# A two-layer transformer trunk with expert retrieval: the 45 V rows that VectorE summed go to TensorE

## The edit

Which engine sums a V row is decided in the simulation, at the moment at which ScalarE's work on the row is planned. Before, a row went to VectorE if three or more rows were waiting for TensorE, none was waiting for VectorE and the next slot's rows had not landed. Now every row goes to TensorE. The simulation runs with that, so that the orders of all engines are made anew by the same rules; ScalarE writes a diagonal matrix for each of the 1024 rows.

```diff
         elif key[0] == "r":
             state["r"] += 1
-            by[key[1]] = int(len(rows["pe"]) >= PE_ROWS and len(rows["dve"]) == 0 and state["u"] not in landed)
+            by[key[1]] = 0
             rows["dve" if by[key[1]] else "pe"].append(key[1])
             us = 0.7 if by[key[1]] else 1.0
```

## The program it belongs to

```python
def _peer(h, w_q, sub_keys, u_tab, v_tab):          # per chunk of 128 tokens
    q = (xc @ w_q).reshape(C, PEER_HEADS, 2, PEER_HALF)
    s = jnp.einsum('thpd,hpkd->thpk', q, sub_keys)
    ...                                             # top 16 of 128 x 128 keys for each of 8 heads
    a = jnp.einsum('thkd,td->thk', u_tab[eidx], xc)
    w = g * jax.nn.gelu(a)
    return jnp.einsum('thk,thkd->td', w, v_tab[eidx])

for l in range(DEPTH):
    x = x + _mixer_block(_rms(x, g_mix_norm[l]), ...)
    x = x + _peer(_rms(x, g_ffn_norm[l]), ...)
```

## The kernel as it stood

| | |
|---|---|
| time, median of 3 (range) | 2994.68 us (2991.9 to 2995.11) |
| the profiled execution: time, span | 2995.3 us, 2993.5 us |
| TensorE matmul busy | 2658.8 us, 89% |
| VectorE busy | 2049.6 us, 68% |
| ScalarE busy | 1486.5 us, 50% |
| GpSimd busy | 1170.5 us, 39% |
| bytes moved by DMA, mean rate | 1198.55 MB, 400 GB/s |
| V rows on VectorE (line 1550) | 45, busy 57.8 us |
| matmul records of the V rows on TensorE (line 1265) | 3916, four for a row |

### One profiled run, no edit

The page is one execution under the profiler, slowest core; times in us unless marked ns, Lnnn a source line. Parts: engine busy times, 40 slices in busy tenths (PEclk is TensorE's granted clock), DMA queues, the critical chain, the costliest instruction groups (busy, mean ns, idle before and its releaser), DMA issues.

```text
span 2993.5 us, 29340 instructions
## 1 busy us (share of the span) xinstructions
PE 2658.8 (89%) x8492; PEld 1469.1 (49%) x8492; DVE 2049.6 (68%) x5035; ACT 1486.5 (50%) x4089; POOL 1170.5 (39%) x1028
## 2 busy tenths in 40 slices
PE   8988888999899789999899998989999988777777
PEld 7753455745565345554455553754455543222222
DVE  3478687687699964566557888677657888644444
ACT  3247444387355543447534555458734555433333
POOL 0234422245344443434434344334434444434342
PEclk9999999999999999999999999999999999999999
DMA  6699998899999999999999999999999999999997
GB/s 230 246 401 404 418 380 339 311 420 421 421 421 414 398 416 421 421 421 421 421 422 421 420 418 420 394 421 413 421 421 421 421 409 421 411 421 422 422 421 330
DMA packets 167342, 1198.55 MB, mean 400 GB/s; under 512 B 19856, under 2 KB 20112, under 8 KB 22160
## 3 DMA queue, kind: packets, MB, share of 16 engines
q0 software_dynamic: 147456, 1073.81, 86.9%
q1 hardware_dynamic: 19728, 122.86, 10.2%
HBM read 1194.50 MB, written 2.10 MB: 400 GB/s over the span
## 4 chain that ended last, share of the span: by engine, by line
PE 43%; DMA 36%; DVE 11%; ACT 6%; issue 3%; POOL 1%; DVEq 0%; ACTq 0%; SPq 0%; POOLq 0%
DMA ring<-in_uv,idx 34%; PE psY L1265 25%; PE psP L1138 7%; PE psP L1145 5%; DVE ring L1539 4%; PE psP L1142 2%; ACT L909 1%; ACT L1100 1%; ACT ring L1109 1%; POOL ring L886 1%; PE psT L1123 1%; ACT wgt L1105 1%; DMA wr<-in_w_out 1%; DMA wr<-in_w_in 1%; PE psS L1173 1%
## 5 line engine op out<-in xcount | busy, mean ns | idle before, releaser
L1265 PE MATMUL psY<-ring 128*128 128x512 f32 x3916 | 1845.8, 614 | 281.5 <-ACT ring L1109 278.3
L886 POOL DMA_INDIRECT ring<-in_uv,idx x1024 | 1170.3, 1143 | 1794.0 <-PE psY L1265 1570.7
L1539 DVE CUSTOM_DVE_ANT_0 ring<-ring,htok 128x1024 f32<-128x1024 f32 x1024 | 1238.4, 1222 | 685.9 <-DMA ring<-in_uv,idx 680.2
L1265 PEld LDWEIGHTS psY<-ring 128*128 128x128 f32 x3916 | 729.7, 195 | 1236.8 <-issue 1229.5
L1100 ACT ACTIVATE gl<-adot 128x1 f32<-128x1 f32 x1024 | 204.3, 200 | 1006.9 <-DVE adot L1539 1004.2
L1109 ACT ACTIVATE ring<-cst,wgt 128x128 f32<-128x128 f32 x979 | 393.1, 402 | 31.9
L1105 ACT ACTIVATE wgt<-gate,gl 128x1 f32<-128x1 f32 x1024 | 301.7, 295 | 33.2
L1138 PE MATMUL psP<-hT,wr 128*128 128x256 f32 (+1 forms) x1632 | 308.0, 345 | 6.9 <-DMA wr<-in_w_q 5.3
L1138 PEld LDWEIGHTS psP<-hT,wr 128*128 128x128 f32 x1632 | 269.3, 193 | 53.2 <-issue 18.3
L1145 PE MATMUL psP<-wr,hT 128*128 128x256 f32 x1152 | 257.9, 379 | 0.2 <-DMA wr<-in_w_in 0.2
L1145 PEld LDWEIGHTS psP<-wr,hT 128*128 128x128 f32 x1152 | 218.5, 190 | 52.5 <-issue 22.6
(11 more groups left out here) (145 smaller groups left out, 1521.7 us busy)
## 6 DMA issues: line engine op xcount, KB each, us to landing
wr<-in_w_q SPq DMA_DIRECT2D x40, 1024.0 KB, 9.1
wr<-in_w_in SPq DMA_DIRECT2D x34, 1024.0 KB, 9.1
wr<-in_w_out SPq DMA_DIRECT2D x17, 1024.0 KB, 9.4
ring<-in_uv,idx POOLq DMA_INDIRECT x1024, 18.4
ring<-in_w_in SPq DMA_DIRECT2D x10, 1024.0 KB, 16.5
probs<-in_subkeys SPq DMA_DIRECT2D x5, 1024.0 KB, 17.0
ring<-in_w_out SPq DMA_DIRECT2D x3, 1024.0 KB, 4.8
cat<-in_g_ffn SPq DMA_DIRECT2D x5, 512.0 KB, 12.4
```

What stands on the lines that cost most here:

```text
L886: pool.indirect_dma_start(out=ring[:, q % NR], out_offset=None, in_=tables[s // NC], in_offset=bass.IndirectOffsetOnAxis(ap=idx[:, s % NS, ...
L1265: last = nc.tensor.matmul(psY[:, b * 512:(b + 1) * 512], ring[:, r % NR, 0:P], ring[:, r % NR, D + b * 512:D + (b + 1) * 512], start=first ...
L1539: v.tensor_tensor_reduce(out=u, in0=u, in1=htok[:, q // SLOTS % NS], scale=1.0, scalar=0.0, op0=ALU.mult, op1=ALU.add, accum_out=adot[:, J ...
```

## Measured

Change in run time: +2.9%.

The changed kernel takes 3081.38 us (3079.4 to 3081.96), the kernel before 2993.8 us in the same comparison: a ratio of 1.0292, 95% interval 1.0274 to 1.0310. That is 87.6 us more, where 12 us more were forecast, and outside the range.

The account below looks back on a forecast made before the run. The prediction took the transfers as the bound nearly everywhere; of 19 us more TensorE work from 450 to 600 us it took 12 us as lost: 2994.7 + 12 = 3006.7 us, predicted as 3006 us, range 2992 to 3024 us.

Parts of the forecast that it names:

- the bound: Nearly everywhere the kernel is bound by the transfers, with the DMA at 421 to 422 GB/s where saturated.
- the stretch where the DMA is not saturated: 450 to 600 us: 326 GB/s instead of 421, 34 us lost, with TensorE the limit and 11 of the rows there.
- the orders made anew: From 450 to 600 us, V rows ahead of projection pieces free places earlier, winning back a third of 34 us: 2983 us.
- the work moved to TensorE: 11 rows between 450 and 600 us at 1.72 us each: 19 us more TensorE work, 12 us taken as lost.
- The condition: Where the DMA is saturated, a change of engine costs nothing as long as the ring's places come free in time.
- the 19 us: Added TensorE work from 450 to 600 us; part returns as projection pieces slide later and VectorE is freed for dot products.
- absorbed by the saturated DMA: Most of the 77 us for 45 rows on TensorE lies where the DMA is saturated and costs nothing.
- The six rows: Rows from 750 to 825 us: could cost up to 10 us, counted as nothing to 3 us with DMA at 421 GB/s.

## Afterwards

### Why the prediction was wrong

The prediction had the bound right, counted the rows in the stretch where the DMA is not saturated, and took the orders made anew only for a way to win time, 11 us. The last is the step that failed: the new orders cost 62 us, and its sum had no term for that. A second term, the work moved to TensorE, was too small: 12 us forecast, 26 us measured.

**The bound.** The kernel is bound by its transfers wherever the fetches are fed; the forecast said that the end moves by the DMA time lost or won, as long as the places of the ring (the ten buffers that the fetches fill) come free in time. The bound holds: at the end both kernels move 422 GB/s, and the loss is in stretches where the rate fell from 406 to 421 GB/s down to 351 to 395 GB/s. The condition left out that a fetch also needs its indices.

**The work moved.** The forecast counted 19 us of added TensorE work between 450 and 600 us and took 12 us of it as lost, since part was to come back. With the orders of before kept and only the 45 rows moved to TensorE, the kernel took 3018.9 us, 26 us more: at slot 256 the stream of fetches stood 17 us behind, so that little of the 19 us came back, and the rest was lost around 1950 us, where twelve of the rows lie (slots 605 to 630) that the forecast had taken as absorbed by the saturated DMA. So this term was less than half of what it measured. The six rows that were to cost 0 to 3 us from 750 to 825 us cost nothing.

**The orders.** The forecast named the orders made anew only as the strongest way to a faster kernel, with V rows ahead of the projection pieces and 11 us won back. The first half came about: by slot 240 the changed kernel was 34 us ahead of the kernel before. But the pieces that had been overtaken belong to the front (the work that prepares the next steps) and lead to their indices. These were written at 917.9 us instead of 832.9 us, and at 1671.2 us instead of 1604.9 us, and GpSimd stood idle for 35.7 and 56.7 us, its ring empty. From about 2040 to 2430 us, between the first fetch of step 5 and the first dot product of step 6, another 46 us were lost, of which some 14 came back. Here the indices were not late: they were ready 66 us ahead of their first fetch (11.5 us before), and the places came free late, with 235.6 us of wait for them instead of 196.8 us. That the front, running early, held up the V rows is not shown: with the precedence of the V rows in the simulation turned off the indices were as early, 68 us ahead, and 6 us were lost there. So what makes the places late in this stretch stays open.

**The main cause of the measured outcome is the order of the work, not its amount.** Of the 87.6 us, 26 us are the work, measured with the old orders kept, and the other 62 us are the difference between two kernels that both sum all 1024 rows on TensorE and differ in their orders (3018.9 and 3081.4 us). With the first 24 of the 45 rows left on VectorE, only three more had changed engine ahead of step 4, 5 us of work; its first index came 24 us late all the same. The reverse agrees: with the new orders kept and the 45 rows back on VectorE, at the moment when their weights are ready, the kernel took 3083.9 us, no less than the change, and its wait for indices was 233.9 us against 233.0. Seen from this side the work is worth nothing (the mean granted clock was 0.961 against 0.971, which may have taken back a part), so how the 87.6 us divide depends on which of the two is changed first; in both ways the order is the larger part. And one number of the plan, the due time of the front of steps 2 and 3 set 106 us earlier, brought the kernel with all rows on TensorE from 3081.4 to 3021.7 us. The 77 us that 45 rows would cost on a TensorE that is the limit everywhere lie near the 87.6 us by coincidence.

**How the orders came about.** The orders come from a simulation of the kernel, made when it is built, which gives V rows precedence over all else while 8 or more of the 10 places have landed and not been summed. With this rule off the first index of step 2 came at 854.2 us instead of 917.9 us and the wait for indices fell to 140.9 us, so the rule is how the V rows overtook the front at step 2. VectorE may have been the valve that kept the ring below that mark, as the old rule sent it a row just when three or more were waiting for TensorE; this is argued from the code and not shown. With the precedence off the kernel still took 3054.2 us, since the V rows then waited behind the front, so that rule is not the whole of the 62 us. Why the front of steps 6 and 7 ran early against the stream was not tested on its own; its due times are fixed numbers, and the stream was 55 us late by then.

The trace before shows where there was room. The first index of step 2 was written 74.5 us ahead of its first fetch and that of step 6 11.5 us ahead, but at step 4 GpSimd already waited 8.3 us for it: it was written at 1604.9 us and the fetch went out at 1605.4 us. The delay of 85 us was more than step 2 had to spare, and the one of 66 us came where there was nothing to spare.

The Trainium skill, "Perfetto Trace Analysis", section "Optimization Strategy", advises to find the gaps on the engine that one optimizes for and what blocks it there. In this case the DMA's gaps lead to the waits of GpSimd, which issues the fetches: its wait for the indices grew by 87 us (145.9 to 233.0 us), its wait for places by 41 us (1570.7 to 1612.0 us), 39 us of which lie in the stretch that lost the last 46 us.

### What to carry to other kernels

Where a plan decides the order, a change of one choice in it is a change of every list behind it: judge the moved work and the new order apart, by keeping the old lists and moving the work alone. Look in the trace before for what is produced just in time (here the indices of step 4, half a microsecond ahead of their use), for there nothing takes up a delay. Taking away a small side path can cost more than its work: 45 rows were 58 us on VectorE and would be 77 us on TensorE, and with the orders that their move brought about the kernel took 87.6 us more.

### What was not expected of the hardware

A TensorE that is busy for less time can go with a slower stretch: 133.4 us of 150 against 141.9 us from 1500 to 1650 us, when what was missing was work to do, not room. The costliest operations took what they did before (a matmul record of the V rows 613 ns against 614, a dot product 1224 ns against 1222), so nothing here speaks for contention.
